# Order of the high-part and low-part matmuls in an MLP up product

## What was changed

The loop over the four contraction steps is split into two: first the four high-part matmuls of a panel and bank, then the four low-part ones. The order of additions in a bank changes with it; operands, widths, banks, waits and signals are the same.

```diff
@@ -524,6 +524,9 @@
                                 k = 4 * u + kk
                                 c = kk * 512 + j * P
                                 mm(psum(bank + j), whi[:, u % 2, c:c + P], xT[:, k, :], start=k == 0, stop=False)
+                            for kk in range(4):
+                                k = 4 * u + kk
+                                c = kk * 512 + j * P
                                 last = mm(psum(bank + j, SEQ), wlo[:, u % 2, c:c + P], xT[:, k, 0:SEQ],
                                           start=False, stop=k == KD - 1)
                             if u == 3 and j < 3:
```

## What the kernel has to compute

```python
# first block, one layer
hn = rmsnorm(h, g_pre_ffn[l])
ff = jnp.square(jax.nn.relu(hn @ mlp_w1[l])) @ mlp_w2[l]      # 2048 -> 8192 -> 2048
# second block, two layers
h = rmsnorm_2(x, mlp_norm[l])
x = x + jnp.square(jax.nn.relu(h @ w_up[l])) @ w_down[l]
```

## The kernel as it stood

| | before |
|---|---|
| time, median of 3 runs | 3493.59 us (3493.07 to 3494.93) |
| span of the profiled execution | 3497.8 us |
| TensorE matmul busy | 3360.6 us, 96% |
| TensorE weight load busy (overlaps) | 2838.9 us, 81% |
| VectorE busy | 1854.1 us, 53% |
| ScalarE busy | 1465.0 us, 42% |
| up product's high-part matmuls (L526) | x3072, 1085.4 us, mean 399 ns |
| up product's low-part matmuls (L527) | x3072, 862.5 us, mean 281 ns |

### Its profile

The page is one execution under the profiler, slowest core; times in us unless marked ns, Lnnn a source line. Parts: engine busy times, 40 slices in busy tenths (PEclk is TensorE's granted clock), DMA queues, the critical chain, the costliest instruction groups (busy, mean ns, idle before and its releaser), DMA issues.

```text
span 3497.8 us, 46264 instructions
## 1 busy us (share of the span) xinstructions
PE 3360.6 (96%) x17167; PEld 2838.9 (81%) x17167; DVE 1854.1 (53%) x1871; ACT 1465.0 (42%) x1629; POOL 464.0 (13%) x629
## 2 busy tenths in 40 slices
PE   7988899999999989989999999999999999999998
PEld 6887578888888868878888888887877888888886
DVE  5667445555544454554555554445465555554445
ACT  4234344333444444464433344444446433344443
POOL 4995110000000010540000000000063000000000
PEclk9998599999999999999999999999999999999999
DMA  6442155555555545425555555555541555555553
GB/s 193 141 138 97 66 182 186 184 188 184 190 192 194 193 152 193 151 74 186 186 184 188 183 190 194 194 194 174 188 167 64 195 187 185 187 185 192 194 194 135
DMA packets 181106, 598.30 MB, mean 171 GB/s; under 512 B 16144, under 2 KB 16368, under 8 KB 141056
## 3 DMA queue, kind: packets, MB, share of 16 engines
q1 hardware_dynamic: 179600, 589.58, 50.1%
q0 software_dynamic: 1408, 7.41, 0.6%
HBM read 594.86 MB, written 2.10 MB: 171 GB/s over the span
## 4 chain that ended last, share of the span: by engine, by line
PE 86%; POOL 4%; DVE 4%; ACT 2%; POOLq 2%; issue 2%; DVEq 1%; DMA 0%; ACTq 0%; SPq 0%
PE ps L461 49%; PE ps L526 20%; PE ps L527 10%; DVE wlo L1515 1%; POOL x L2187 1%; POOL x L2192 1%; POOLq L2191 1%; POOLq L2184 1%; ACT whi L1017 1%; POOL x L2189 1%; POOL x L2190 1%; PE ps L491 1%; PE ps L613 0%; PE ps L944 0%; PE ps L615 0%
## 5 line engine op out<-in xcount | busy, mean ns | idle before, releaser
L1515 DVE TENSOR_TENSOR wlo<-raw,whi 128x2048 fp32r<-128x2048 f32 (+2 forms) x565 | 1293.1, 2289 | 1413.2 <-ACT whi L1017 1412.3
L1017 ACT CAST whi<-raw 128x2048 fp32r<-128x2048 f32 (+3 forms) x572 | 1071.1, 1873 | 1656.7 <-PE ps L461 1022.6
L526 PE MATMUL ps<-xT,whi 128*128 128x512 f32 x3072 | 1085.4, 399 | 0.0
L527 PE MATMUL ps<-xT,wlo 128*128 128x256 f32 x3072 | 862.5, 281 | 0.0
L461 PE MATMUL ps<-whi,stage 128*128 128x512 f32 x3232 | 802.4, 390 | 2.8 <-DVE wlo L1515 2.4
L461 PEld LDWEIGHTS ps<-whi,stage 128*128 128x128 f32 x3232 | 606.6, 188 | 130.6 <-DVE wlo L1515 3.8
L526 PEld LDWEIGHTS ps<-xT,whi 128*128 128x128 f32 x3072 | 577.2, 188 | 143.9 <-DVE wlo L1515 0.2
L527 PEld LDWEIGHTS ps<-xT,wlo 128*128 128x128 f32 x3072 | 580.2, 189 | 0.0
L461 PE MATMUL ps<-whi,xT 128*128 128x512 f32 (+1 forms) x2048 | 512.3, 387 | 9.5 <-DVE wlo L1515 6.5
L461 PEld LDWEIGHTS ps<-whi,xT 128*128 128x128 f32 x2048 | 380.5, 189 | 92.2 <-DVE wlo L1515 10.5
L461 PE MATMUL ps<-wlo,stage 128*128 128x512 f32 x1616 | 433.4, 390 | 0.0
(11 more groups left out here) (402 smaller groups left out, 1983.2 us busy)
## 6 DMA issues: line engine op xcount, KB each, us to landing
raw<-in_mlp_w SPq DMA_DIRECT2D x128, 1024.0 KB, 5.3
raw<-in_w_up SPq DMA_DIRECT2D x128, 1024.0 KB, 5.7
raw<-in_w_down SPq DMA_DIRECT2D x128, 1024.0 KB, 4.8
raw<-in_w_in SPq DMA_DIRECT2D x100, 1024.0 KB, 5.0
raw<-in_w_o SPq DMA_DIRECT2D x32, 1024.0 KB, 4.8
raw<-in_w_out SPq DMA_DIRECT2D x16, 1024.0 KB, 4.8
raw<-in_w_in SPq DMA_DIRECT2D x16, 832.0 KB, 4.5
raw<-in_w_uq SPq DMA_DIRECT2D x8, 768.0 KB, 4.3
```

Of the source, the lines that this page charges most:

```text
L526: mm(psum(bank + j), whi[:, u % 2, c:c + P], xT[:, k, :], start=k == 0, stop=False)
L527: last = mm(psum(bank + j, SEQ), wlo[:, u % 2, c:c + P], xT[:, k, 0:SEQ], start=False, stop=k == KD - 1)
L1017: act.copy(whi[:, u % 2, 0:width], raw[:, u, 0:width]).then_inc(sig["hi"], 1)
L1515: tt(wlo[:, u % 2, 0:width], raw[:, u, 0:width], whi[:, u % 2, 0:width].bitcast(F32), SUB).then_inc(sig["lo"], 1)
```

## Timing with the edit

| | before | after |
|---|---|---|
| time, median of 10 runs | 3494.2 us (3492.92 to 3498.62) | 3486.55 us (3483.51 to 3491.11) |
| span of the profiled execution | 3497.8 us | 3489.3 us |

A forecast was written before the change was run, and what follows sets the result against it. The prediction took TensorE to bound the up product; saving 7.5 ns on each of 3072 pairs, 23 us, was its only gain from 3494.2 us. It forecast 3472 us, range 3466 to 3497.

The forecast's parts named there:

- the order of the matmuls would reach the end: Up product: TensorE sets the pace, busy 367.75 of 368.00 us, so whatever a matmul gains or loses reaches the end.
- two widths in turn are what costs: Up product: alternating 512- and 256-column matmuls takes 353.3 ns a pair, while matmuls of one width go faster.
- counter-case: Up product: 10 ns belong to 512-column matmuls staying on one bank, narrow weight loads unhidden; 3508 us; slower 0.14.
- The size of the loss, 10 ns a pair: Up product: 353.3 ns a pair measured against 343 ns estimated for matmuls of one width.
- a line through 226.9 ns at 512 columns and 123.3 ns at 272: Down and first-layer input products: slope 0.43 ns a column, giving 116 ns for 256 columns, 343 ns a pair.
- 272-column point: First layer's input product: twelve matmuls of 272 columns take 1.48 us, 123.3 ns each.
- second sign of a loss: Two 512/320 alternating panels of the latent columns: 391 ns a pair, against 371 ns on the line, end included.
- three quarters of the loss would go: Up product: width changes twice per four pairs instead of eight times, saving 7.5 ns on each of 3072 pairs, 23 us.
- the feeding engines could follow: Up product: feeding engines and DMA can follow a panel 0.12 us shorter.

## Afterwards

### Why the prediction was right in its direction and wrong in its size

**The main cause.** TensorE sets the pace in the up product, and in most orders that mix 512-column and 256-column matmuls it loses time against rows of one width. In the alternating order a pair of them took 353.3 ns from start to start; in the order of the change, four wide and then four narrow, it takes 350.8 ns. 2.5 ns on 3072 pairs is 7.7 us, and 7.65 us were measured. The floor is 346.7 ns: rows of one width settle at 226.7 ns for 512 columns and at 120.0 ns for 256. So the change took 2.5 of the 6.6 ns that were to be had, and left 4.1 ns.

That the two figures agree so closely is in part luck, as the kernel before varies by as much by itself: in a later set of 19 executions 8 took 3486.2 to 3488.9 us and 11 took 3493.1 to 3499.2 us. No trace shows one of the shorter ones. If its first up product stayed in the 346.7 ns rhythm described below, 59 panels of 16 pairs would save 107 ns each, by estimate 6.3 us, about that difference; this is not shown.

**That the order of the matmuls would reach the end: right.** TensorE was busy for 367.75 of 368.00 us of the first up product at full granted clock, and the time followed its pace. In three more variants that brought no new wait the time agreed with the pace, each against the kernel before in the same set of runs (3496.2 us): with 16 wide and then 16 narrow ones in three panels of four it took 15.4 us less where the panels give 14.4; with two wide and two narrow ones in turn 16.1 us less where they give 15.4; and with all matmuls 512 wide 305 us more, in one run, where they give 307.

**That two widths in turn are what costs: right in part.** With the narrow matmuls widened to 512 columns, still alternating high and low weights on one bank, every start came 226.7 ns after the last, with no loss at all; so the loss needs both widths. But a change of width is not enough for it: the same alternating order also ran for a while at the floor of 346.7 ns a pair. The prediction's counter-case, that wide matmuls are slow because they stay on one PSUM bank, is wrong: 16 wide ones round four banks and 16 wide ones in rows of four on a bank both made panels of 5567 ns. Nor did narrow ones in a row stay above 123.3 ns, as it had them do for their weight loads: they ran at 120.0 ns.

**The size of the loss, 10 ns a pair: too large.** It was 6.6 ns. The prediction drew a line through 226.9 ns at 512 columns and 123.3 ns at 272, and read 116 ns at 256. The narrow matmuls settle at 120.0. What is added to the columns at the full clock of 2.4 GHz is the same for both widths: 226.7 - 512/2.4 = 13.3 ns and 120.0 - 256/2.4 = 13.3 ns, so the columns over the clock plus that amount would have given the floor, and the line through two measured points did not. Its 272-column point was no steady one: those twelve starts, 121 to 126 ns apart, are the first at full clock (granted 0.50 up to 204.2 us, 1.00 from 204.3 us), and from 206 to 212 us they average 125.5. So its floor came out at 343 ns instead of 346.7. Its second sign of a loss, 391 ns a pair in two panels that alternate 512 and 320 columns, holds their start and end; from start to start a pair there takes 234 + 146 = 380 ns. And 7.5 ns on 3072 pairs, 23 us, would have led to 3470.6 us; the forecast of 3472 gives no reason for the difference.

The Trainium skill, in TensorE: Matmul & The Clock Gate, section "Back-to-back issue gap", also gives for a single matmul by itself a gap of columns over 2.4 GHz plus a constant. This trace agrees with the form, but its constant is 13.3 ns where the page has 2.5, with a weight load ahead of every matmul here. By that rule alone the order of the matmuls would not matter; the runs show that it does.

**That three quarters of the loss would go because three quarters of the changes of width go: wrong, and this is the larger miss.** 2.5 of 6.6 ns went, 38%. The loss is not a price per change. Above the 5547 ns that a panel of 16 pairs takes at the floor, it was 107 ns for 16 changes from narrow to wide (alternating), 26 ns for 8 (two and two), 66 ns for 4 (the change), 20 ns for 1 (16 and 16). After a row of narrow matmuls the next five wide ones start 233, 236, 228, 233 and 231 ns apart before they settle at 227; a row of four never gets through that (232.3 ns each on average), and its narrow ones, 118.6 ns, give back little. In two and two the narrow ones come 112 to 119 ns apart and give back most of it. And the alternating order has no price of its own: in panels 2 to 4 of the first up product it ran at 346.7 ns a pair, without loss, and after a wait at the start of the sixth panel at 353.3 ns for the rest, as in nearly all of the second and third up product. So the alternating order fell into a rhythm and kept it, and the change exchanged its longer rhythm for one that loses about three fifths as much.

**That the feeding engines could follow: right for the change, with little to spare.** The prediction gave no number for it. `wlo` of a group's second panel (a group is four panels) was typically ready 440 to 470 ns ahead of its first matmul before, and 360 to 390 ns after; the smallest lead was 53 ns before, which is the wait just named, and 180 ns after. Where 16 wide and then 16 narrow matmuls ended all four tiles together at the end of the panel, that lead was gone: TensorE waited once a group, and the time rose to 3495.2 us although the panels without a wait were 46 ns shorter than those of the change.

What stays open is why a wide matmul behind a narrow one starts late and what chooses the rhythm; the trace shows starts, and lengths that are modelled, and none of the runs looks inside the engine. No run forced the alternating order into its shorter rhythm.

### What to carry to other kernels

Read the pace of a bound TensorE from start to start over a whole period of the pattern, in several stretches: one instruction order can have two rhythms, and line totals of busy time hide both. Take the floor from a stretch where matmuls of that very width have followed each other for a while, and don't scale a loss with the number of transitions: here eight changes a panel lost less than four. Set a gain of this size against the spread of the kernel before: here one was as large as the other. When matmuls are put in longer rows, look at what they signal: ending all tiles together cost more than the rows gained.

### What the runs showed of the hardware

- The same alternating instructions ran at 346.7 and at 353.3 ns a pair in one execution, at one granted clock (1.00); with the four banks taken in turn, at 5561 and 5634 ns a panel of 16 pairs.
- 16 wide matmuls behind 16 narrow ones need five starts (233, 236, 228, 233, 231 ns) to come down to 226.7; the narrow ones behind them begin early (113, 119) and settle at 120.0.
- A matmul that adds to the PSUM bank of the one right before it is no slower for that: 226.7 ns from start to start, with all matmuls 512 wide and eight in a row on one bank.
